# One order for the first mixer: indexer and pooling first, attention in head pairs, the last projection and the output projection placed between the attention steps

## The edit

The pooling columns become column block 2 and move ahead of the blocks with the keys and queries. Indexer scores start as soon as two tiles are turned, eight buffers hold their relu instead of two, and the pooling state and map are done ahead of the attention. The attention runs over 20 pairs of heads that share a key/value head, with four score buffers; the scale of the scores is folded into the copy of the queries with a minus sign, so that a minimum gives the bias of exp directly. The last three tiles of the last projection block and eight of the ten output products are cut into steps of one chunk of the contraction; six steps (four from the fifth pair on) are placed in each pair. The output projection goes by tile, not by half, and residual add, norm, turning and logits of the first three tiles move between the pairs of tiles 3 and 4. Of the first expert weights, one pair's gate and up and one pair's down are requested after the last product with the values, the others after the last output product; the normed rows are stored in two parts, the second one between those requests.

```diff
-        rl = cut(ring, 1024).rearrange("p (a n) -> p a n", a=2)
-        pool_out = rl.rearrange("p a n -> p (a n)").rearrange("p (a n) -> p a n", a=2)
-        sm = cut(ring, 1024).rearrange("p (a n) -> p a n", a=2)
-        pr = cut(ring, 1024).rearrange("p (a n) -> p a n", a=2)
-        pT = cut(ring, 1024).rearrange("p (a n) -> p a n", a=2)
+        rl = cut(ring, 4096).rearrange("p (a n) -> p a n", a=8)
+        sm = rl[:, 0:4, :]
+        pT = rl[:, 6:8, :]
...
+        heads_in = [[R[:, j, lo + P * g:lo + P * (g + 1)] for lo in (OQI, OQ) for g in range(4)] for j in range(NT)]
...
+        idx = lambda b, lo, hi: [("index", (b - 1) * NIH + h) for h in range(lo, hi)]
         tasks = [("proj", 0, 0), ("proj", 0, 1), ("turn", 0)] + [("proj", 0, j) for j in range(2, NT)]
-        tasks += [("proj", 1, j) for j in range(NT)]
-        tasks += [("proj", 2, 0)] + [("turn", 1 + j) for j in range(NT)]
-        idx = lambda b: [("index", (b - 1) * NIH + h) for h in range(NIH)]
-        tasks += idx(1) + [("proj", 2, 1), ("proj", 2, 2)] + idx(2) + [("proj", 2, 3), ("proj", 2, 4), ("proj", 3, 0)]
-        tasks += idx(3) + [("proj", 3, j) for j in range(1, NT)] + [("pool", m) for m in range(4)]
-        tasks += [("turn", 6 + j) for j in range(NT)] + idx(4) + [("pool", m) for m in range(4, 8)]
-        NPROJ = 28
...
+        tasks += [("proj", 1, 0), ("proj", 1, 1), ("turn", 1), ("proj", 1, 2), ("turn", 2)] + idx(1, 0, 4)
+        tasks += [("proj", 1, 3), ("turn", 3)] + idx(1, 4, 8) + [("proj", 1, 4), ("turn", 4), ("pool", 0), ("turn", 5)]
+        tasks += [("pool", 1)] + idx(2, 0, 2) + [("pool", 2)] + idx(2, 2, 4) + [("pool", 3)] + idx(2, 4, 6)
+        tasks += [("pool", 4)] + idx(2, 6, 8) + [("pool", 5)] + idx(3, 0, 2) + [("pool", 6)] + idx(3, 2, 4)
+        tasks += [("pool", 7)] + idx(3, 4, 6) + [("proj", 3, 0)] + idx(3, 6, 8) + [("proj", 3, 1)] + idx(4, 0, 4)
+        tasks += [("proj", 3, 2)] + idx(4, 4, 8) + [("state", 0), ("state", 1), ("proj", 3, 3)]
+        tasks += [("map", g) for g in range(NG + 1)] + [("proj", 3, 4), ("proj", 4, 0), ("proj", 4, 1), ("turn", 6)]
+        UNIT = {t: n for n, t in enumerate(t for t in tasks if t[0] not in ("turn", "index"))}
+        NPRE = len(UNIT)
+        UNIT |= {("proj", 4, j): NPRE + j - 2 for j in range(2, NT)}
...
+        unit_bank = lambda n: ps[4 + n % 4] if n < NPRE else ps[(5, 7)[(n - NPRE) % 2]]
+        tile_bank = lambda n: ps[(7, 5)[n % 2]]
...
-            return (3 - q) * QC
+            return {0: 3, 1: 2, 3: 1, 4: 0}[q] * QC
...
+                if q == 2:
+                    src = a["par_w_in"][0, :, 0:PW_].rearrange("(p c) n -> p c n", c=C)
+                elif q < 5:
...
-            for q in range(2, 7):
+            for q in range(2, 5):
+                dense(q)
+            sp.wait_ge(s_pev, UNIT["state", 1] + 1)
+            for k in range(2):
+                sp.dma_start(out[5 + 4 * k][0, 0], pool_out[k][0:HIST, :]).then_inc(s_poo, 16)
+            for q in (5, 6):
                 dense(q)
...
-            sp.wait_ge(s_poe, 1)
-            for k in range(2):
-                sp.dma_start(out[5 + 4 * k][0, 0], pool_out[0:HIST, k, :]).then_inc(s_poo, 16)
+            store_rows(1, 0, range(0, 3))
+            sp.wait_ge(s_pv, NU)
+            gate_ups(0, 0, wgu[0], s_wgu[0][0])
+            downs(0, 2, wdn[1], s_wd[0][1])
+            sp.wait_ge(s_ops, 2 * NT)
             sp.wait_ge(s_kvo, 16 * 6)
-            sp.wait_ge(s_poo, 16 * 2)
-            sp.wait_ge(s_pv, NU)
-            for i in range(2):
-                gate_ups(0, 2 * i, wgu[i], s_wgu[0][i])
-                downs(0, 2 * i, wdn[i], s_wd[0][i])
+            downs(0, 0, wdn[0], s_wd[0][0])
...
                     b = IDX_TILES[u // NIH]
                     act.wait_ge(s_is, u + 1)
-                    if u >= 2:
-                        act.wait_ge(s_ia, u - 1)
-                    act.activation(rl[0:ROWS[b], u % 2, 0:nkeys(b)], ps[2 + u % 2][0:ROWS[b], 0:nkeys(b)],
+                    if u >= 8:
+                        act.wait_ge(s_ia, u - 7)
+                    act.activation(rl[0:ROWS[b], u % 8, 0:nkeys(b)], ps[2 + u % 2][0:ROWS[b], 0:nkeys(b)],
                                    ACT.Relu).then_inc(s_ie, 1)
 
...
                 n, r = nkeys(b), ROWS[b]
-                act.wait_ge(s_nm, u + 1)
-                if u >= 2:
-                    act.wait_ge(s_ptp, u - 1)
-                act.activation(pr[0:r, u % 2, 0:n], sm[0:r, u % 2, 0:n], ACT.Exp, bias=st[0:r, 10 + u % 2:11 + u % 2],
-                               scale=SCALE, accum_out=st[0:r, 12 + u % 2:13 + u % 2]).then_inc(s_ex, 1)
+                act.wait_ge(s_sm, u + 1)
+                act.activation(sm[0:r, u % 4, 0:n], sm[0:r, u % 4, 0:n], ACT.Exp, bias=st[0:r, 20 + u % 4:21 + u % 4],
+                               scale=-1.0, accum_out=st[0:r, 10 + u % 4:11 + u % 4]).then_inc(s_ex, 1)
 
             def probsT(u):
                 b = u // NH
...
+            exp(1)
+            for g in range(NP2):
+                if g + 1 < NP2:
+                    exp(2 * g + 2)
+                    exp(2 * g + 3)
+                probsT(2 * g)
+                probsT(2 * g + 1)
+                if 1 <= g <= 3:
+                    proj_copy(4, g + 1)
+                heads(g)
+                if 1 <= g <= 4:
+                    heads_turned(g)
+                if g >= 8:
+                    j = g // 4 - 2
+                    if g % 4 == 0:
+                        square(1, j, 2 * j + 2)
+                    elif g % 4 == 2:
+                        hT_copy(1, j, 0)
+            square(1, 3, 8)
+            hT_copy(1, 3, 2)
+            square(1, 4, 10)
+            hT_copy(1, 4, 0)
...
+            for b in (2, 3):
                 index_add(b)
                 top_k(b)
...
+            heads_rope(0)
             index_add(4)
             top_k(4)
...
-                if u >= 2:
-                    dve.wait_ge(s_ex, u - 1)
-                dve.tensor_tensor_reduce(sm[0:r, u % 2, 0:n], ps[2 + u % 2][0:r, 0:n], index[0:r, b, 0:n], 1.0, -3.0e38,
-                                         ALU.add, ALU.max, st[0:r, 20 + u % 2:21 + u % 2]).then_inc(s_sm, 1)
-                dve.wait_ge(s_sm, u + 1)
-                dve.tensor_scalar(st[0:r, 10 + u % 2:11 + u % 2], st[0:r, 20 + u % 2:21 + u % 2], -SCALE, None,
-                                  ALU.mult).then_inc(s_nm, 1)
+                if u >= 4:
+                    dve.wait_ge(s_ptp, u - 3)
+                dve.tensor_tensor_reduce(sm[0:r, u % 4, 0:n], ps[2 + u % 2][0:r, 0:n], index[0:r, b, 0:n], 1.0, 3.0e38,
+                                         ALU.add, ALU.min, st[0:r, 20 + u % 4:21 + u % 4]).then_inc(s_sm, 1)
...
             def normed(u):
...
-                link(dve.reciprocal(st[0:r, 22 + u % 2:23 + u % 2], st[0:r, 12 + u % 2:13 + u % 2]))
-                dve.tensor_scalar(pr[0:r, u % 2, 0:n], pr[0:r, u % 2, 0:n], st[0:r, 22 + u % 2:23 + u % 2], None,
+                link(dve.reciprocal(st[0:r, 56 + u % 2:57 + u % 2], st[0:r, 10 + u % 4:11 + u % 4]))
+                dve.tensor_scalar(sm[0:r, u % 4, 0:n], sm[0:r, u % 4, 0:n], st[0:r, 56 + u % 2:57 + u % 2], None,
                                   ALU.mult).then_inc(s_pr, 1)
...
+            def tile_add(n):
+                j, hf = n // 2, n % 2
+                r = ROWS[j]
+                acc = tile_bank(n)
+                dve.wait_ge(s_ops, n + 1)
+                xs = x[0:r, j, hf * 512:hf * 512 + 512]
+                if r == P:
+                    dve.tensor_tensor(xs, xs, acc[0:r, :], ALU.add).then_inc(s_res, 1)
...
-            for u in range(NU):
-                if u + 1 < NU:
-                    masked(u + 1)
-                normed(u)
+            masked(1)
+            for g in range(NP2):
+                normed(2 * g)
+                normed(2 * g + 1)
+                if g + 1 < NP2:
+                    masked(2 * g + 2)
+                    masked(2 * g + 3)
+                if g < 4:
+                    heads_rope(g + 1)
+                elif g == 4:
+                    dve.wait_ge(s_pev, NPRE)
+                    dve.memset(ps[6][64:P, 144:180], 0.0).then_inc(s_lz, 1)
+                    dve.wait_ge(s_gain, 32)
+                elif g % 4 == 2:
+                    tile_add(2 * (g // 4 - 1))
+                elif g >= 8 and g % 4 == 0:
+                    tile_add(2 * (g // 4 - 2) + 1)
+                elif g >= 8 and g % 4 == 1:
+                    norm_tile(1, g // 4 - 2)
+            dve.wait_ge(s_poo, 32)
+            tile_add(7)
+            norm_tile(1, 3)
+            tile_add(8)
...
+            def proj_steps(q, j):
+                n = UNIT["proj", q, j]
+                if j == 0:
+                    dense_ready(q)
+                if q == 0:
+                    pe.wait_ge(s_ht, j + 1)
+                if n >= NPRE:
+                    pe.wait_ge(s_pev, max(NPRE, n - 1))
+                elif n >= 4:
+                    pe.wait_ge(s_pev, n - 3)
```

(232 more changed lines are left out.)

218 lines of the change are left out of this document (89 added, 129 removed).

## The computation

```python
def parallel_mixer(h, pos, pool_hist, past_k, past_v, past_ki, w_in, pool_w, pool_scale, w_out):
    proj = jnp.einsum('btd,de->bte', h, w_in)            # 1024 -> 512 + 1608 columns
    xp, q, k, v, qi, ki, wi = jnp.split(proj, cuts, axis=-1)
    q, k, qi, ki = ...                                   # partial rotary
    y_pool, new_hist = pool_mixer(xp, pool_hist, pos, pool_w, pool_scale)
    y_att = dsa_mixer(q, qi, wi, pos, k_all, v_all, ki_all)
    y = jnp.einsum('btc,cd->btd', jnp.concatenate([y_pool, y_att], axis=-1), w_out)

def dsa_block(q, qi, wi, q_pos, k_all, v_all, ki_all):
    index = sum over heads of relu(qi . ki) * wi         # only keys of the query's or earlier 64-chunks
    top_idx = top_k(index, min(256, L // 4))
    s = (q . k) * HEAD_DIM ** -0.5 on the kept keys
    o = softmax(s) @ v

# each layer: x += mixer(rmsnorm(x)); x += hier_moe(rmsnorm(x))   (32 experts, 2 per token); last rmsnorm
```

## Where the time went without the edit

| | before |
|---|---|
| median of 3 runs | 1255.17 us (1254.06 to 1257.37) |
| profiled execution: time, span | 1254.9 us, 1253.0 us |
| mean granted TensorE clock | 0.871 of full speed |
| busy: PE, DVE, ACT, POOL | 79%, 29%, 22%, 16% |
| bytes read from and written to HBM | 268.76 MB, 26.03 MB |

### Its profile

How to read it: one execution, slowest core, us unless ns; L and a number is a source line. 1 busy time by engine, 2 the same in 40 slices (tenths; PEclk the granted TensorE clock), 3 DMA queues, 4 the chain that set the end, 5 groups by cost and what they waited for, 6 DMA issues and landing times.

```text
span 1253.0 us, 12376 instructions
## 1 busy us (share of the span) xinstructions
PE 995.7 (79%) x4396; PEld 541.7 (43%) x4396; DVE 366.5 (29%) x943; ACT 275.5 (22%) x581; POOL 201.5 (16%) x266
## 2 busy tenths in 40 slices
PE   6989898678799379977887299899965997877760
PEld 4544466334345334323332177777752443233320
DVE  3028862433312511000000631931243010000007
ACT  4121212334402111111110442233221111011102
POOL 0000000700000022211111453235001211111110
PEclk9988897557799689989989599999976998889995
DMA  8110210300190479999999604213168999999946
GB/s 252 53 54 1 68 67 1 110 1 2 54 385 31 159 269 376 419 420 421 420 419 356 221 20 140 67 68 135 67 235 330 401 391 423 421 421 421 385 182 226
DMA packets 66679, 278.65 MB, mean 222 GB/s; under 512 B 15837, under 2 KB 22877, under 8 KB 40138
## 3 DMA queue, kind: packets, MB, share of 16 engines
q1 hardware_dynamic: 56842, 259.16, 52.7%
q0 software_dynamic: 9792, 18.90, 4.0%
HBM read 268.76 MB, written 26.03 MB: 235 GB/s over the span
## 4 chain that ended last, share of the span: by engine, by line
PE 57%; DMA 21%; DVE 13%; ACT 4%; issue 3%; SPq 2%; POOL 1%; POOLq 0%; DVEq 0%; ACTq 0%
DMA ring<-in_moe_w_up 18%; PE bank L1458 15%; PE bank L1229 11%; PE bank L1238 10%; PE bank L1208 6%; PE bank L1471 4%; PE bank L1328 3%; PE bank L1275 3%; DVE ring L964 1%; PE bank L1316 1%; DVE m L963 1%; PE bank L1243 1%; DVE ring L1000 1%; PE bank L1398 1%; DVE ring L989 1%
## 5 line engine op out<-in xcount | busy, mean ns | idle before, releaser
L1458 PE MATMUL bank<-ring,mid 128*64 128x512 f32 x992 | 246.2, 653 | 57.5 <-DMA ring<-in_moe_w_up 53.7
L1458 PEld LDWEIGHTS bank<-ring,mid 128*64 128x64 f32 x992 | 82.7, 151 | 217.8 <-issue 204.2
L1238 PE MATMUL bank<-dw,hT 128*128 128x402 f32 (+1 forms) x384 | 154.3, 563 | 1.3 <-PE bank L1243 1.3
L1208 PE MATMUL bank<-con,mid 128*128 128x128 f32 (+2 forms) x538 | 85.6, 306 | 54.9 <-DVE mid L896 39.0
L1471 PE MATMUL bank<-ring,mid 128*64 128x512 f32 x496 | 113.3, 597 | 19.3 <-issue 11.9
L1208 PEld LDWEIGHTS bank<-con,mid 128*128 128x128 f32 (+2 forms) x538 | 72.0, 198 | 92.3 <-issue 40.0
L1238 PEld LDWEIGHTS bank<-dw,hT 128*128 128x128 f32 x384 | 76.8, 203 | 75.2 <-issue 44.0
L632 ACT ACTIVATE mid<-bank 128x512 f32<-128x512 f32 (+4 forms) x112 | 59.3, 563 | 215.6 <-PE bank L1471 125.2
L1113 DVE TENSOR_TENSOR mid<-mid,bank 128x256 f32<-128x256 f32 x32 | 13.5, 421 | 309.2 <-ACT mid L795 309.2
L1229 PE MATMUL bank<-dw_high,hT_high 128*128 128x512 f32 (+1 forms) x240 | 95.9, 400 | 2.6 <-POOL dw_low L562 1.7
L1229 PE MATMUL bank<-dw_low,hT_high 128*128 128x512 f32 (+1 forms) x240 | 94.0, 392 | 0.0
(11 more groups left out here) (170 smaller groups left out, 1064.6 us busy)
## 6 DMA issues: line engine op xcount, KB each, us to landing
ring<-in_moe_w_gate SPq DMA_DIRECT2D x62, 1024.0 KB, 13.6
ring<-in_moe_w_up SPq DMA_DIRECT2D x62, 1024.0 KB, 16.8
ring<-in_moe_w_down SPq DMA_DIRECT2D x62, 1024.0 KB, 18.5
dw<-in_gm_w_in SPq DMA_DIRECT2D x4, 2048.0 KB, 19.7
ring<-y_rows SPq DMA_DIRECT2D x8, 1024.0 KB, 7.9
dw<-in_par_w_in SPq DMA_DIRECT2D x4, 1608.0 KB, 9.0
dw<-in_par_w_out SPq DMA_DIRECT2D x2, 2048.0 KB, 8.2
dw<-in_moe_w_gate SPq DMA_DIRECT2D x4, 1024.0 KB, 5.6
```

Source lines behind the costliest of these rows:

```text
L1208: return pe.transpose(dst, src, ident[0:k, 0:k])
L1238: ins = pe.matmul(bank[:, 0:w], lhs, dw[:, q % 2, c, 0:w], start=(c == 0), stop=(c == C - 1))
L1458: ins = pe.matmul(ps[2 + b][64 * k:64 * k + 64, :].rearrange("p (w n) -> p w n", w=2), xT[:, b, c, 64 * k:64 * k + 64], w[:, k, :, c, :], ...
```

## Expected

Latency, not work, was taken to hold the first mixer: attention from 193 to 345 us plus 40 us tail put experts at 390 instead of 446 us. The weights' stream cut the gain to 32 us: 1223 us, between 1204 and 1243.

## On the chip

Faster: a run takes 7.5% less time than it did.

| | before | after |
|---|---|---|
| median | 1254.62 us (1252.37 to 1257.37, 4 runs) | 1160.6 us (1156.95 to 1163.39, 4 runs) |
| profiled execution, span | 1253.0 us | 1155.1 us |
| mean granted TensorE clock | 0.871 | 0.916 |
| ratio after / before | | 0.9248, 95% interval 0.9213 to 0.9283 |

The kernel takes 7.5% less time, 94 us. The forecast was 32 us.

The account below looks back on a forecast made before the run.

Parts of the forecast that it names:

- the main mechanism: First mixer, 218 to 336 us: TensorE waits head by head at clock 0.50; about 70 us of moved work fills waits.
- The cap by the stream of weights: Experts' weights at 420 GB/s: start about 9 us later, pause of nearly 60 us lost; gain somewhat over 30 us.
- The start of the attention: First stage: products, turnings and indexer waits go, pooling map comes in; attention starts near 193 us, not 218.
- The length of the attention: Attention: own work 60 us at full clock plus moved work; about 150 us instead of 118, ending near 345 us.
- The tail behind the attention: Between attention and experts: two short products, two norms, routing; some 40 us left against 110, experts at 390 us.
- The way to the other side: Attention: pair chain longer than its work, end after 385 us, weights 50 us late, kernel about 1262 us; slower 0.06.

## Looking back

### Why the prediction was wrong in size

The direction and the main mechanism were right: the head-by-head attention left TensorE waiting and at half clock, and the moved matmuls fill that. Forecast were 32 us, between 12 and 51; measured were 94 us. Three terms of the forecast were each over 20 us too small: a cap that took 24 us off, the start of the attention (23 us) and its length (21 us). With the tail, which was 4 us longer than forecast, 32 + 24 + 23 + 21 - 4 gives the 96 us by which the experts start earlier.

The main cause of the measured gain is that TensorE neither waits nor loses its clock as it did in the first mixer. Of the 96 us, 31 are waits that are gone (up to the experts it is idle 54.7 us instead of 85.4 us), and 65 are busy time that is gone although the same products are computed (295.3 us instead of 360.6 us). Most of the 65 us is the clock: granted were 0.97 instead of 0.64 in the attention, and 1.00 instead of 0.83 in the first stage behind 80 us. A smaller part, about 14 us by the estimate below, is that the scores of two heads now run together.

The runs show the parts. With the output projection put back behind the attention the kernel takes 1197.9 us instead of 1160.6, so 37 of the 94 us come with the work moved between the later pairs. With 32 useless matmuls then put into that attention it takes 1184.6 us: 13 us faster for more work, at a clock of 1.00 instead of 0.57 to 0.82. The other 57 us are there with the output projection behind the attention; 50 of them are an earlier start of the attention (168.5 us against 218.4).

**The cap by the stream of weights: forecast a loss of 24 us, measured none.** The prediction found that the experts could start 56 us earlier, and then cut the gain to 32 us, because the stream of their weights would start 9 us later than before and have no pause. Its own numbers, a pause of 60 us lost and 9 us of later start, give 51 us and not "somewhat over 30". (In the trace of the kernel before, the DMA stands still from 378 to 410 and from 426 to 438 us: a pause of 44 us, with which the cap comes to 35. And its rows show five slices in a row near 420 GB/s, not six.) But the cap fails as a rule too. In all eight kernels that were profiled the experts' stage took 242 to 246 us from its first product on, whether the first weights had been requested 39, 48 or over 100 us ahead of it. The buffers hold three pairs of experts. An estimate: these 18.9 MB take 45 us at 420 GB/s, and in the kernel after, the DMA moved 399 GB/s for the 49 us from the request to the first product, 19.6 MB. By that, the buffers were about full when the experts started, as they were before, where the loads had paused; what comes earlier than that gains nothing. The prediction itself had 45 us between the end of the attention and the experts, time enough to fill them. And the stream did not start later but 38 us earlier, with the end of the attention. Requesting the weights 20 us later cost 12.8 us, 10 us of them by a later first product, since the rows that the experts gather were stored behind the weights in the same queue. So the stream isn't free of the path, but it didn't cap this gain.

**The start of the attention: forecast 193 us, measured 169.9.** Counted were the moved products and turnings, at full clock, and some waits. Left out was the clock, which stood at 0.83 between 80 and 218 us and is now 1.00; and the eight relu buffers, which take most of the indexer's waits away, are not named, and those waits have no size of their own in it. Holding the relu copies back as with two buffers costs 12.0 us of this stage; eight buffers alone in the kernel before gain 16.4 us of it; running the index scores in lumps costs 5.3 us. The rest of the 48.5 us was not tested part by part: it has the three tiles of the last projection that moved out (two of 5.64 us and a short one, about 14 us), four turnings of the heads with the copies between them (10.7 us, from 184.26 us on in the trace before), and what the order does beside the spreading. The pooling map, which moved in, takes some of that back.

**The length of the attention: forecast 152 us, measured 131.1.** The own work of the attention was put at 60 us at full clock, from its busy time at half clock; with 70 us of moved products and some norms, logits and waits that made 152 us. In the trace after, 123.4 us are busy, of which about 69 are moved products, at their price in one piece, and 9 norms and logits (three times 1.91 and 1.1 us): 45 us are left instead of 60, and 7.6 us of waits. Most of the difference is a thing that the prediction overlooked: the scores of a head pair now run together. Two heads against 512 keys took 1.07 and 1.05 us one after the other before, and take 1.06 us for both after (the first two lines are of the chain before, the third of the chain after):

```profile
303.18 1.05 PE bank L1328 x2
306.46 1.07 PE bank L1328 x2
263.44 1.06 PE bank L1441 x4
```

The Trainium skill, TensorEngine Tiling (Array Packing), section Key Properties, says that different tiles of the array can execute loads and matmuls in parallel; here the two heads use partitions 0 to 63 and 64 to 127, and the trace agrees.

In all, the scores keep TensorE busy 15.7 us after and 43.9 us before, there at the lower clock. What pairing them is worth alone was not tried. An estimate: the eight heads against 512 keys took 8.5 us one by one at full clock (eight times 1.06) and take 4.5 us in pairs; if the other scores gain in the same ratio, 15.7 us would be about 30 without the pairs, so 14 us are the pairing's.

**The tail behind the attention: forecast 45 us, measured 48.7.** Right, but for the gather of the experts' first rows, which takes 8.65 us beside the weights instead of 4.53 us.

**The way to the other side**, a chain per pair longer than its work, so that the attention ends after 385 us, did not come: it ended at 301 us, with TensorE 94% busy (123.4 of 131 us). Its price of 1262 us does not follow from its own numbers either: with the tail of 40 us the experts would have started near 430 us, 16 us earlier than before.

### What to carry to other kernels

Where the matmul engine waits for others in short turns, look at the granted clock of that stretch before pricing a change: work moved into it can cost much less than its own length (64 us of output products, norms and logits came into the attention for 23 us), because it fills waits and also gives back the clock for the work already there. Price every term of a stage at the clock that it will have, not at the one that it had. And before you cap a gain by a stream of loads, ask how much its buffers hold and whether they are full when the work that needs them starts: a pause with full buffers costs nothing.

### What the runs showed of the hardware

Useless matmuls made a kernel faster: 32 float32 matmuls of 128x512 lifted the granted clock of 190 to 266 us to 1.00, where it had been 0.57 to 0.82 in the same stage without them, and took 10.9 us off the attention (97.0 against 107.9 us) and 13.3 us off the kernel. The two levels are 1.2 and 2.4 GHz, and a figure between them is a mean over a stretch; the attention before sat at 0.50 for 46 us on end although TensorE was busy 36 of them: the stretch from 242 to 264 us, busy 16.5 us, and this one behind it:

```profile
264.00:288.00 24.00, 19.55 (x65) 9.52 (x66) 7.26 (x30) 7.90 (x24) 0.00 (x0) 0.50 0.00 1
```

The Trainium skill, TensorE: Matmul & The Clock Gate, section What's actually happening, says that the gate goes by how busy the engine has been recently; the runs agree, but a busy share read at half clock hides it: 16.5 of 22 us busy, at a clock of 0.50, looks like a full engine and is not.

With the index scores in lumps TensorE waited 14.4 us for relu copies, 1.5 us at most at a time, and every stretch of that stage stayed at 1.00; with the relu copies held back, the stretch that holds one wait of 9.7 us stood at 0.74. But short waits alone are no sign of a full clock: in the 46 us at 0.50 of the attention before, no idle time between its matmuls was longer than 1.4 us.
